# First stage of a two-model kernel: bias rows made once and stored by one repeated transfer, the norm's root in the first block, small values moved into the mixer

## What was changed

The bias is now multiplied once: the table has 4 columns (`rel_bias` itself, 32 x 4), so two products give [4, 1024] in four partitions, in PSUM banks 3 and 4. ScalarE copies them to SBUF in the mixer's block, behind the high parts of h (`StartNorm.act_main`). SP stores them in the mixer's `side_loads` after tile 2, with one transfer whose source repeats each of the four rows 128 times. `side_loads` of tile 3 waits for this one store.

The norm: all eight squares are made in the first block, seven adds on VectorE gather them, TensorE sums the one result, and the root and the reciprocal are in the first block too. The mixer's block starts with the spreading. The high part of weight tile 0 moves behind the root; its low part is no longer in the first stage, so the mixer's block makes it at its start (`ring.rest` there, ahead of the scaling).

The loads: table, one-hot, identity, ones and gains are issued on ScalarE's queue. SP loads x, tile 0, the five other constants, tile 1.

The small values: loaded in `side_loads` after tile 2, ahead of the bias store, and worked out in the hooks of tiles 2, 3 and 4 (`SmallValues.wire`), as the second layer has it.

```diff
@@ -569,6 +569,34 @@
     def added(self, kt):
         return self.loaded[kt // 2]
+    def gather_squares(self, dve):
+        for kt in range(1, KT):
+            dve.wait_ge(*self.squared(kt + 1))
+            if kt >= 2:
+                dve.wait_ge(*self.gathered_to(kt - 1))
+            dve.tensor_tensor(self.sq[:, 0, :], self.sq[:, 0, :], self.sq[:, kt, :], ALU.add).then_inc(*self.gathered.inc())
+
+    def sums(self, pe):
+        pe.wait_ge(*self.gathered_to(KT - 1))
+        for tb in range(TB):
+            last = pe.matmul(self.bank[:, tb:tb + 1], self.sq[:, 0, tb * P:(tb + 1) * P], self.v.ones[:, 0:1], start=(tb == 0), stop=(tb == TB - 1))
+        last.then_inc(*self.summed.inc())
+
+    def act_start(self, act):
+        pass
+
+    def dve_start(self, dve):
+        pass
+
+    def pe_before_tile(self, pe):
+        self.spread_to(pe, self.bank, self.v.rstd)
+
+    def act_main(self, act):
+        v = self.v
+        super().act_main(act)
+        for i in range(2):
+            act.activation(v.rel_wide[:, i * S:(i + 1) * S], v.ps[3 + i][0:4, :], ACT.Copy).then_inc(*v.sig("rel_copied").inc())
+
 class DoubleNorm(Norm):
@@ -769,67 +797,58 @@
     nc, sig = v.nc, v.sig
     W, K = REL_W, 1024
-    scratch = v.rel_scratch = nc.dram_tensor("rel_scratch", [4, P * W], F32, kind="Internal").ap()
+    v.rel_scratch = nc.dram_tensor("rel_scratch", [4, P * W], F32, kind="Internal").ap()
...
-    wide, onehot, table = place("rel_wide", [P, 4, W], 84 * K), place("bucket_onehot", [32, W], 64 * K), place("rel_table", [32, 4, P], 68 * K)
-    tables, loaded, gained, made, copied = (sig(n) for n in ("rel_tables_loaded", "constants_loaded", "gains_loaded", "rel_made", "rel_copied"))
+    v.rel_wide, onehot, table = place("rel_wide", [4, W], 84 * K), place("bucket_onehot", [32, W], 64 * K), place("rel_table", [32, 4], 68 * K)
+    tables, loaded, early, made = sig("rel_tables_loaded"), sig("constants_loaded"), sig("norm_constants_loaded"), sig("rel_made")
     gain_squares = sig("gain_squares")
-    small = v.small_values
     with nc.Block() as block:
...
                 sp.dma_start(v.x[:, 2 * i:2 * i + 2, :], v.io["x_t"].rearrange("(k p) t -> p k t", p=P)[:, 2 * i:2 * i + 2, :]).then_inc(*x_loaded[i].dma())
-            sp.dma_start(v.gains[:], v.io["gains"]).then_inc(*gained.dma())
-            for dst, src in v.const_loads:
+            first, second = mixer_first(v)
+            v.ring.load(sp, 0, first)
+            for dst, src in v.const_loads[2:]:
                 sp.dma_start(dst, src).then_inc(*loaded.dma())
-            for n, srcs in enumerate(mixer_first(v)):
-                v.ring.load(sp, n, srcs)
-            sp.dma_start(onehot[:], v.io["c_onehot"]).then_inc(*tables.dma())
-            sp.dma_start(table[:], v.io["rel_rep"]).then_inc(*tables.dma())
-            small.load(sp)
-            for h in range(4):
-                sp.wait_ge(*copied.ge(2 * h + 2))
-                sp.dma_start(scratch[h:h + 1, :].rearrange("a (p w) -> p (a w)", w=W), wide[:, h, :]).then_inc(*v.rel_stored.dma())
-            sp.wait_ge(*loaded.ge(16 * len(v.const_loads)))
+            v.ring.load(sp, 1, second)
+            sp.wait_ge(*loaded.ge(16 * len(v.const_loads[2:])))
...
             pe.wait_ge(*tables.ge(32))
-            for i in range(8):
-                if i >= 4:
-
-                    pe.wait_ge(*copied.ge(i - 3))
-                pe.matmul(v.ps[i % 4][:], table[:, i // 2, :], onehot[:, (i % 2) * S:(i % 2 + 1) * S], start=True, stop=True).then_inc(*made.inc())
+            for i in range(2):
+                pe.matmul(v.ps[3 + i][0:4, :], table[:], onehot[:, i * S:(i + 1) * S], start=True, stop=True).then_inc(*made.inc())
+            pe.wait_ge(*early.ge(48))
+            norm.sums(pe)
         @block.scalar
         def _(act):
-            for kt in range(KT - 1):
+            for dst, src in ((table[:], v.io["rel_bias"]), (onehot[:], v.io["c_onehot"])):
+                act.dma_start(dst, src).then_inc(*tables.dma())
+            for dst, src in v.const_loads[0:2] + [(v.gains[:], v.io["gains"])]:
+                act.dma_start(dst, src).then_inc(*early.dma())
+            for kt in range(KT):
                 norm.square(act, kt)
+            act.wait_ge(*early.ge(48))
+            norm.root_table(act)
+            norm.root(act)
             v.ring.high(act, 0)
-            for i in range(8):
-                act.wait_ge(*made.ge(i + 1))
-                act.activation(wide[:, i // 2, (i % 2) * S:(i % 2 + 1) * S], v.ps[i % 4][:], ACT.Copy).then_inc(*copied.inc())
-            small.act(act)
-            act.wait_ge(*loaded.ge(16 * len(v.const_loads)))
-            norm.root_table(act)
...
             dve.memset(v.ones_row[:], 1.0)
-            dve.wait_ge(*gained.ge(16))
             order(dve.memset(v.ones_gain[:], 1.0))
+            norm.gather_squares(dve)
+            dve.wait_ge(*early.ge(48))
             dve.tensor_tensor(v.ones_gain[:, :, 1], v.gains[:, 48:56], v.gains[:, 48:56], ALU.mult)
             dve.tensor_tensor(v.gain_pair[:], v.gains[:, 48:56], v.gains[:, 64:72], ALU.mult).then_inc(*gain_squares.inc())
-            norm.gather_squares(dve)
-            v.ring.rest(dve, 0)
-            small.dve_sums(dve)
-            small.dve_lambda(dve)
+            norm.reciprocal(dve)
     sig.stage_end()
@@ -1753,11 +1772,15 @@
     loads = ExpertLoads(v)
     def side_loads(sp, n):
+        if n == 2 and v.layer.start == 0:
+            v.small_values.load(sp)
+            sp.wait_ge(*sig("rel_copied").ge(2))
+            sp.dma_start(v.rel_scratch.rearrange("h (p w) -> h p w", w=REL_W), v.rel_wide[:].unsqueeze(1).to_broadcast([4, P, REL_W])).then_inc(*v.rel_stored.dma())
         if n == 2:
...
         if n == 3:
-            sp.wait_ge(v.rel_stored.sem, 64)
+            sp.wait_ge(v.rel_stored.sem, 16)
             for h in range(4):
                 src = v.rel_scratch[h:h + 1, 127:127 + P * (REL_W - 1)].rearrange("a (p w) -> p (a w)", w=REL_W - 1)[:, 0:896]
@@ -1773,6 +1796,8 @@
         if first == 2:
             loads.issue(sp, 3)
+    if layer.start == 0:
+        v.small_values.wire(tiles)
     dense = Dense(v, None, tiles, banks=v.ps[0:2], ring=v.ring)
     m.dense = dense
     tiles[-4].needs = sig("dve_took").ge(gate_adds)
@@ -3082,7 +3107,7 @@
     io["w_spatial_t"] = np.transpose(inp["w_spatial"], (0, 3, 1, 2))
     io["b_spatial_r"] = np.transpose(np.repeat(inp["b_spatial"].reshape(L, 2, 2, 1, P), 64, axis=3).reshape(L, 2, P, P), (0, 2, 1, 3))
-    io["rel_rep"] = np.repeat(inp["rel_bias"][:, :, None], P, axis=2)
+    io["rel_bias"] = inp["rel_bias"]
     io["w_forget"] = np.pad(inp["att_w_in_2"][0][:, 3072:3088], ((0, 0), (0, P - 16)))
```

## The computation

```python
h = rms_norm(x, g_mix[i])                  # x * rsqrt(mean(x * x) + EPS) * g
(a_q, a_k, a_v, s_z, ..., c_q, c_k, c_v, d_uv) = jnp.split(h @ w_in[i], offsets, axis=-1)
...
bias = jnp.transpose(rel_bias[t5_bucket(kpos[None, :] - qpos[:, None])], (2, 0, 1))   # depends on k - q only
p1 = softmax(q1 @ k1 * scale + bias); p2 = softmax(q2 @ k2 * scale + bias)
w = p1 - lam * p2                          # lam from exp(sum(lambda_q1 * lambda_k1)) and its pair
```

## The kernel as it stood

| | us |
|---|---|
| median of 3 runs | 3653.16 |
| the runs | 3651.70, 3653.16, 3654.98 |
| the profiled execution, its own time | 3652.09 |
| its span in the profile | 3650.3 |

### Profiler output for the unedited kernel

One profiled execution on the slowest core, in us unless ns is written; L12 is line 12 of the kernel. 1 busy time (PEld: TensorE's weight loads), 2 busy tenths in 40 slices (PEclk: granted clock), 3 DMA queues, 4 the chain that ended last, 5 costly groups with the idle time before them and its releaser, 6 DMA issues. The chain is left out here.

```text
span 3650.3 us, 41915 instructions
## 1 busy us (share of the span) xinstructions
PE 3420.4 (94%) x17436; PEld 2449.3 (67%) x17436; DVE 1612.1 (44%) x2462; ACT 1138.2 (31%) x1765; POOL 79.8 (2%) x69
## 2 busy tenths in 40 slices
PE   7989998999989989998999988999999999989998
PEld 5767875444437767877444446876788888778887
DVE  3664542111125564552111114434656655466665
ACT  4553321010014454332101003444333344533333
POOL 0000000000000000000000000000000000000000
PEclk9999997999999999998999999999999999999999
DMA  5112254999982212235899992321222322122322
GB/s 168 53 44 79 65 182 189 409 409 409 409 335 95 76 45 67 73 110 209 352 409 409 409 409 100 105 82 47 81 93 94 103 73 78 58 70 93 104 93 70
DMA packets 324091, 616.69 MB, mean 169 GB/s; under 512 B 10864, under 2 KB 210288, under 8 KB 323904
## 3 DMA queue, kind: packets, MB, share of 16 engines
q1 hardware_dynamic: 323904, 614.01, 46.0%
HBM read 609.75 MB, written 4.23 MB: 168 GB/s over the span
## 5 line engine op out<-in xcount | busy, mean ns | idle before, releaser
L421 PE MATMUL bank<-h_hi,w_hi 128*128 128x512 f32 x1864 | 741.3, 398 | 11.1 <-DVE w_lo L207 10.0
L422 PE MATMUL bank<-h_lo,w_hi 128*128 128x512 f32 x1864 | 729.1, 391 | 0.0
L423 PE MATMUL bank<-h_hi,w_lo 128*128 128x512 f32 x1864 | 728.6, 391 | 0.0
L207 DVE TENSOR_TENSOR w_lo<-w_raw,w_hi 128x2048 fp32r<-128x2048 f32 (+1 forms) x209 | 424.1, 2029 | 224.9 <-ACT w_hi L199 224.4
L2063 PE MATMUL bank<-expert_w,gathered 128*64 128x512 f32 x2048 | 455.0, 599 | 30.6 <-DMA expert_w<-in_w_exp_up 27.2
L199 ACT ACTIVATE w_hi<-w_raw 128x2048 fp32r<-128x2048 f32 (+1 forms) x209 | 355.4, 1701 | 242.2 <-PE bank L423 203.8
L421 PEld LDWEIGHTS bank<-h_hi,w_hi 128*128 128x128 f32 x1864 | 351.5, 189 | 101.5 <-issue 16.5
L423 PEld LDWEIGHTS bank<-h_hi,w_lo 128*128 128x128 f32 x1864 | 351.3, 188 | 75.3
L422 PEld LDWEIGHTS bank<-h_lo,w_hi 128*128 128x128 f32 x1864 | 351.7, 189 | 73.0 <-issue 1.9
L2063 PEld LDWEIGHTS bank<-expert_w,gathered 128*64 128x64 f32 x2048 | 153.9, 138 | 314.7 <-issue 314.7
L2063 PE MATMUL bank<-expert_w,hidden_t 128*64 128x512 f32 x1024 | 228.5, 599 | 10.8 <-DMA expert_w<-in_w_exp_down 10.8
(11 more groups left out here) (411 smaller groups left out, 4599.8 us busy)
## 6 DMA issues: line engine op xcount, KB each, us to landing
expert_w<-in_w_exp_gate SPq DMA_DIRECT2D x64, 2048.0 KB, 23.9
expert_w<-in_w_exp_up SPq DMA_DIRECT2D x64, 2048.0 KB, 23.8
expert_w<-in_w_exp_down SPq DMA_DIRECT2D x64, 2048.0 KB, 23.9
w_raw<-in_ffn_w_up SPq DMA_DIRECT2D x44, 1024.0 KB, 5.1
w_raw<-in_w_branch_gate SPq DMA_DIRECT2D x64, 512.0 KB, 4.1
w_raw<-in_w_in SPq DMA_DIRECT2D x22, 1024.0 KB, 5.3
w_raw<-in_ffn_w_down SPq DMA_DIRECT2D x22, 1024.0 KB, 4.9
w_raw<-in_hgrn_w_in SPq DMA_DIRECT2D x16, 1024.0 KB, 5.3
```

Source lines behind the costliest of these rows:

```text
L207: dve.tensor_tensor(self.w_lo[n % 2][:, 0:e], self.raw[n % self.RAW][:, 0:e], self.w_hi[n % 2][:, 0:e].bitcast(F32), ALU.subtract).then_in ...
L421: pe.matmul(out, st[0], mv[0], start=(j == 0), stop=False)
L422: pe.matmul(out, st[0], mv[1], start=False, stop=False)
L423: last = pe.matmul(out, st[1], mv[0], start=False, stop=(j == len(g.steps) - 1))
```

## Forecast, written ahead of the run

TensorE, busy 94% of the span, was taken as the bound. The front's 24.7 us gain and tile 3's stall net +33.0, plus 1.5 for slower restart: 3652.1 + 33.0 + 1.5 = 3686.6, on the median 3688; range 3675 to 3701.

## Measured

New time over old: 1.0125, so slower.

The changed kernel takes 3700.64 us (median of 4 runs, 3696.91 to 3702.54) against 3652.83 before (4 runs, 3651.70 to 3654.98): a ratio of 1.0125, 95% interval 1.0112 to 1.0138. It is 47.8 us slower; the forecast was 34.8 (3688 less 3653.2), with a range up to 3701: the median lies 0.4 us inside it, and two of the four runs above it. The profiled execution took 3699.85 us, with a span of 3698.1.

The account below looks back on a forecast made before the run.

Parts of the forecast that it names:

- The sign and its cause: Whole kernel: slower at 87%, because TensorE stands 57.7 us for weight tile 3 behind the bias store.
- The slow store: Bias store from four partitions at about 26 GB/s, 80 us, making the kernel slower, range 3675 to 3701; chance 84%.
- tile 4 was hidden: Weight tile 4, issued after the store's landing: ready at 122.6 us, wanted by TensorE at 129.4, so no wait.
- The front: Start up to the first dense product: shortened by 24.7 us, with that product at 19.5 us instead of 44.24.
- The store: One 2.097 MB bias transfer from four partitions: 80 us at 26 GB/s, moving from 26.0 to 106.0 us.
- How tile 3 came to wait: SP's queue: tile 3 issued from 30.8 us, its slow-engine share behind the store, landing at 109.9; net +33.0 us.
- The slow restart: TensorE at tile 3 after standing: its first products run slower, costing 1.5 us more.
- Nothing more lost behind 130 us: Rest of the kernel after the stall at tile 3: no further time lost behind 130 us.
- The hidden store: Bias store at 101 GB/s or more, four engines each moving a sixteenth: nothing waits, 3628.5 us; chance 9%.
- later transfers slip past the store: Tile 3 on time, tile 4 decides: +25.4 + 1.5 us, 3680; given 14 of the slow case's 84%.
- The scaling from the forget rows: Bias store's rate taken from a 16-partition store's 101 GB/s, falling with partitions: 101/4 = 25 GB/s, 83 us.
- The other reading: Bias store's rate falling with partitions from the wide 410 GB/s: 12.8 GB/s, 164 us, some 3771; chance 3%.

## Looking back

### Why the prediction was right

**The sign and its cause: right, step by step.** The slow store, at 25 GB/s (taken: 26), was the case with 84% of the chance. Tile 3 landed behind it, TensorE waited for the low part of tile 3, started again slower, and tile 4 was hidden.

**The front: right, 0.7 to 0.8 us off.** Next block 15.7 forecast, 16.51 found; scaling 18.0 and 18.72; first product 19.5 and 20.27. The step that was short is the loads beside x: 0.7 us was allowed, but the last pair of x was squared from 9.98, not 9.4, and the store's issue came at 25.71 instead of 25.2.

**The store: right in kind, 4 us short.** Forecast to move from 26.0 to 106.0; SP woke at 111.12, so it took some 84 us: 2.097 MB at 25, not 26 GB/s. Tile 3 landed at 114.87 (109.9 forecast) and was ready at 119.1 (114.1), so the net of this step is +38.1 where the sum has +33.0. Some four of the five us are the rate; the rest is the later start and the loads behind the store.

**How tile 3 came to wait: right, but for SP.** The prediction had SP issue tile 3 near 30.8 and the tile's share on the slow engines land behind the store. In the run SP was held until 73.2, a cost that the prediction put at nothing without a word. When SP came free, twelve sixteenths of each transfer went past the store on the engines that the store did not use, and only the share on its four engines waited: 3.7 us from SP's wake to the landing, where 3.5 were forecast. So the hold cost nothing here, as a tile is there only when its last share is.

**The slow restart: right.** 1.5 us forecast. Tile 3 began 38.1 us later than before, tile 4 39.8 us later: 1.7 us.

**What the sum did not have:** the 8.0 us behind the first gate. "Nothing more lost behind 130 us" was wrong. Of the 13 us between forecast and result, 5 (39.7 at the gate less 34.5 of the sum) are mostly the store's term and 8 are these. That the time still lies in the range, by 0.4 us, is luck: the upper bound was set for a store of 88 us (a sixteenth of 380 GB/s) and a start up to 4 us later, the store took 84 and the start was 0.8 us late, and what was left of the bound happened to hold 8 us for which the prediction had no term. The mechanism was right; the size was not that sure.

**The rivals.** The hidden store fell, and with it the mechanism that four engines would each move a sixteenth: four engines were indeed busy (2 to 3 tenths of 16), but at 6 GB/s each, and sixteen engines on a single partition moved no more together. The rule of the Trainium skill that stood behind that rival (DMA: Bandwidth & Descriptors, Why a DMA increments its semaphore by 16 and not by 1) agrees with the trace on the count of engines, and says nothing of the rate that was found. That later transfers slip past the store was partly so: the humps in the DMA view are tile 3 and the spatial weights on free engines, but the share on the slow ones still landed last. With the store on a queue of its own the price was nearly the same, by other waits.

**The scaling from the forget rows** (16 partitions at 101 GB/s, falling in proportion to 4) was the step on which all hung, and the runs bear out both of its points: 100 GB/s from 16 and 25 from 4. The other reading, a rate that falls from 128 in proportion, fails at 16 partitions (51 by it) and at 4 (12.8). But the proportion is not one of partitions: it fails from 64 to 32 (200 both) and from 4 to 1 (25 and 26). That a sixteenth of the wide rate is 26 as well was a coincidence: in the run four engines moved 6 GB/s each, and none its sixteenth.

### What to carry to other kernels

A broadcast store is not cheap because its source is small: look at how many partitions it reads (four neighbours fed no more than one here) and divide the bytes by what a narrow store in the same trace has moved. Keep copies of the rows in more partitions (here the first 16 were enough, and the matmul made the copies by repeating a table's columns, at 3.6 us for 4 columns and 3.8 for 128; whether fewer partitions that lie further apart do as well was not tried), and put a slow transfer neither ahead of a weight tile on its queue nor beside it on the same engines.

### What was not expected of the hardware

- A slow store held the queue that issued it, not only what lands behind it: three of SP's next issues took 30.98, 4.50 and 11.09 us where they take 0.6, 1.0 and 0.4 behind a store of 128 partitions, and 0.6, 4.5 and 4.7 behind one of 16. Why SP is held these runs do not show.
- A source of 64 partitions moved no faster than one of 32 (200 GB/s both), where 128 moved 400.
- One partition fed as much as four side by side, some 26 GB/s, with sixteen engines 40 to 90% busy on it in most slices: a busy DMA share is not a rate.
- A tile on another queue moved three quarters in 5 us and its last quarter in 54 us, on the four engines that the store held.
- The same code of 16357 TensorE records took 3401.8 to 3412.9 us in thirteen executions, with 96 to 115 us withheld by the granted clock, and the time at which it starts did not tell how much.
